# Hybrid decoder trunk on eight cores: residual stores and two projection loads at other steps, and a rearranged first stretch

## The chip, the cores and the metric

The kernel runs on all 8 cores of one Trainium2 chip. Each core computes one sequence of the batch and shares nothing with the others but the memory. The metric is the time on the device of the slowest core in microseconds. The engines of a core are TensorE (PE in the profile), VectorE (DVE), ScalarE (ACT), GpSimd (POOL) and SyncE (SP). Each has its own program and they meet at semaphores. GpSimd and SyncE issue the transfers.

## The reference

The trunk has 4 layers of width 1024 over 2048 positions for each of 8 sequences. In a layer one input projection feeds three groups of heads, and a gated MLP follows:

```python
for l in range(DEPTH):
    h = rmsnorm(x, attn_norm[l])
    q, k, v, g, gk_low, s5_u, rg_x, rg_gate = jnp.split(h @ w_in[l], splits, axis=-1)
    y_gla = gla_mixer(q, k, v, g, gk_low, w_gk_up[l], b_gk[l], gla_norm[l])   # chunks of 64, 4 heads
    y_s5 = rmsnorm(s5_mixer(s5_u, ...), s5_norm[l])                           # complex diagonal states
    y_rg = rmsnorm(rglru_mixer(rg_x, rg_gate, ...), rg_norm[l])               # gated recurrence, conv 4
    x = x + jnp.concatenate([y_gla, y_s5, y_rg], axis=-1) @ w_out[l]
    h = rmsnorm(x, mlp_norm[l])
    x = x + conv_ffn(h, w_up[l], mlp_conv_w[l], mlp_conv_b[l], w_down[l])     # D_FF = 2816, conv 3, gelu * gate
return rmsnorm(x, final_norm)
```

## The kernel before

**Tiles and slots.** A core's 2048 positions are cut into 4 tiles of 512, and with 4 layers this gives 16 blocks n = 0 to 15 (layer n // 4, tile n % 4). Activations lie transposed, channels on partitions. The work is staged in 17 slots t = -1 to 15. Slot t computes the MLP of block t and, beside it, the mixer of block n = t + 1. A slot has 30 steps s. In steps 0 to 21 TensorE multiplies up tile s (a `u` half and a `g` half, 8 matmuls each), in steps 22 to 29 the down tiles, 22 matmuls each. The mixer's products stand between them: gkl, u0, u1, rx0, rx1, rg0, rg1 in steps 0 to 3, the four v loads' products from step 4, the S5 input product H in step 5, q, k, g in steps 6 to 11, scores and attention products in 12 to 17, the output projection (`oproj`, op 0 to 7) in 22 to 25. The order in every engine is written out by hand. SyncE and GpSimd have no clock of their own: a step number there only gives the order in the queue, and an instruction goes out once those before it have, and once its semaphore is reached.

**Residual.** `XB[n % 2]` holds the residual of a block in fp32. VectorE adds the projection to it (('ad', i), steps 23 to 26), norms it (`norm2`, ('n2', k), steps 27 and 28) into `Af`, and adds the down tiles ('add', i) in steps 22 to 29. SyncE stores it to `xs` in four pieces of 512 KB, at steps 24, 26, 28 and 29 (line 1544), each after its second addition, and loads it back four blocks later. The input norm of the next layer is taken in `n1_square`, `n1_sum`, `n1_rstd`, `n1_apply`, stored to `hm`, and comes back as `Am` at step 26 (line 1514).

**Weights.** GpSimd's program loads all weights, and the transfer casts fp32 to bf16. `ring` has 4 buffers for up tiles (512 KB in bf16) and down tiles (704 KB); `ring_load` of tile q + 4 waits until tile q has been used. `mring` has 6 buffers for the mixer's tiles of 256 KB, each issued when its buffer's last user is done. The tiles rg0 and rg1 of block n + 1 are issued at step 25, behind op 4 and op 5. The S5 input goes out to `us` and comes back as `u4` in eight loads (lines 1498 and 1503, steps 2 and 3), and H waits for them.

**First stretch.** In slot -1 there is no MLP. Before it come constants (`constants`), the S5 powers (`small`, 26 short VectorE steps in a row with a wait between each), and the norm of x_d[0] into `Am`. The input norms of the other three tiles of layer 0 are computed beside the mixer of block 0: `pn_load`, `pn_square`, `pnorm` (ones matmuls), `pn_rstd`, `pn_apply`, then a store to `hm`. Norm 1 takes x_d[3] from `x3f`, norm 2 takes x_d[1] in `XB[1]`. `setup(0, ...)` builds the S5 matrices of layer 0 in scratch that is cleared first. Banks M0 to M3 of the 8 PSUM banks belong to the mixer, banks 0 to 3 to the MLP; slot -1 uses bank 0 only for norm sums and 2 and 3 for setup.

Of the kernel before, what the change touches and what calls it, by code (L numbers as in the profile page):

```python
# [67 lines left out]
def build_program():  # L68
# [98 lines left out]
    xcb = A_("xcb", [128, 2, 512], BF16)  # L167
    vtok = A_("vtok", [128, 4, 512], BF16)
# [16 lines left out]
    rx = tw  # L185
    x3f = at_("x3f", [128, 8, 512], F32, interm0)
# [45 lines left out]
    cst_dve = Steps(sem("cst_dve"), ['ones', 'e0', 'e1', 'e2', 'hpi', 'up', 'ln8', 'D0', 'gse', 'p0', 'p1', 'p2', 'p3', 'p4', 'p5', 'p6'])  # L232
    cst_act = Steps(sem("cst_act"), ['e', 'l', 'dt', 'eA', 'sn', 'cs'])
    cst_pool = Steps(sem("cst_pool"), ['E5'])
# [64 lines left out]
    SUT = lambda l: SU0 if l == 0 else SUn  # L299
    slots = range(-1, NB)  # L300
# [11 lines left out]
    def tensor_program(e):  # L312
# [108 lines left out]
        def mix(n, s):  # L421
            if s == 0:
# [157 lines left out]
        e.wait_ge(cb_l.h, cb_l.after(3))  # L580
        pnorm(0)
        for t in slots:
            n, b = t + 1, t % 4
            for s in range(NQ):
                q = t * NQ + s
                if t >= 0 and s < NJ:
                    if s == 0:
                        e.wait_ge(mx_dve.h, mx_dve.end(t))
# [31 lines left out]
                if n < NB:  # L620
# [8 lines left out]
                    if t < 0 and s in (3, 16):  # L629
                        pnorm(1 if s == 3 else 2)  # L630
# [5 lines left out]
    def scalar_program(e):  # L636
# [163 lines left out]
        def n1_square(t, i):  # L800
# [3 lines left out]
            elif i == 1 and t < 0:  # L804
# [16 lines left out]
        def pn_square(i):  # L821
            if i == 2:
                e.wait_ge(hs_l.h, hs_l.after(1))
            elif i == 1:
                e.wait_ge(pn_pe.h, pn_pe.at(0, 'o'))
# [6 lines left out]
        def pn_rstd(i):  # L832
            e.wait_ge(pn_pe.h, pn_pe.at(i, 'o'))
            exp_set()
            if i > 0:
                e.wait_ge(pn_dve.h, pn_dve.end(i - 1))
            pn_act.did(act(fcv[0][:], B(0), AF.Ln, bias=eps_of[1024]), i, 'ln')
            e.wait_ge(pn_act.h, pn_act.at(i, 'ln'))
            pn_act.did(act(fcv[0][:], fcv[0][:], AF.Exp, scale=-0.5), i, 'ex')
            gelu_set()  # L840
# [42 lines left out]
        cst_act.did(act(S0['tA'][:], S0['tA'][:], AF.Exp), 0, 'eA')  # L883
        e.preload_act_table(AF.Sin)
# [6 lines left out]
        pn_square(0)  # L891
        pn_rstd(0)
        for t in slots:
            n = t + 1
            for s in range(NQ):
# [14 lines left out]
                if s > NJ:  # L910
                    n1_square(t, s - NJ - 1)
                if n < NB:
# [12 lines left out]
    def vector_program(e):  # L925
# [23 lines left out]
        def constants():  # L949
# [7 lines left out]
            cst_dve.did(e.memset(gse[:], 0.0), 0, 'gse')  # L957
            e.wait_ge(pp_l.h, pp_l.after(1))
# [5 lines left out]
        def small():  # L964
# [6 lines left out]
            kr, ki = kap[:, 0, :], kap[:, 1, :]  # L971
# [11 lines left out]
            did(e.tensor_copy(out=th8[:], in_=S0['wf'][:, :, 8]))  # L983
            e.wait_ge(cst_act.h, cst_act.at(0, 'cs'))
# [18 lines left out]
        def setup(l, w):  # L1003
# [11 lines left out]
            if w == 'b':  # L1015
# [9 lines left out]
                e.wait_ge(su_pool.h, su_pool.at(l, 'Bw'))  # L1025
# [4 lines left out]
            elif w[0] == 'e':  # L1030
# [4 lines left out]
                if l == 0:  # L1035
                    e.wait_ge(cst_pool.h, cst_pool.end(0))
# [7 lines left out]
            elif w[0] == 'x':  # L1044
# [8 lines left out]
                e.wait_ge(su_pool.h, su_pool.at(l, 'X'))  # L1053
# [112 lines left out]
        def mix(n, s):  # L1166
# [88 lines left out]
            elif 23 <= s <= 26:  # L1255
# [4 lines left out]
                mx_dve.did(tt_(xv, xv, ps[:, M0:M0 + 2, :], ALU.add), n, ('ad', i))  # L1260
# [37 lines left out]
        def pn_apply(i):  # L1298
            e.wait_ge(pn_act.h, pn_act.end(i))
            for k in K8:  # L1300
                out, src = (Am if i == 0 else Af)[:, k, :], (x3f if i == 1 else XB[1])[:, k, :]
                pn_dve.did(stt_(out, src, pcol(0, PP_AN + k), fcv[0][:], ALU.mult, ALU.mult), i, k)
# [34 lines left out]
        pn_apply(0)  # L1337
        for w in ('b', 'xr', 'xi'):
            setup(0, w)
        for t in slots:  # L1340
            n = t + 1
            for s in range(NQ):
# [18 lines left out]
                if n < NB:  # L1361
# [4 lines left out]
                    if t < 0 and s in (12, 18):  # L1366
                        pn_apply(s // 6 - 1)
# [4 lines left out]
                if s >= 25:  # L1372
                    n1_sum(t, s - 24)
# [7 lines left out]
    def pool_program(e):  # L1381
# [26 lines left out]
        def clears(l):  # L1408
            if l > 0:
                e.wait_ge(mx_dve.h, mx_dve.at(4 * l - 1, ('fm', 1, 1)))  # L1410
            su_pool.did(e.memset(SUT(l)['Bw'][:], 0.0), l, 'Bw')
            su_pool.did(e.memset(SUT(l)['X'][:], 0.0), l, 'X')

# [6 lines left out]
        def mix(n, s):  # L1420
# [34 lines left out]
        for i, (out, c0, c1) in enumerate(((identb, CC_ID, CC_ID + 128), (maskb, CC_MASK, CC_MASK + 128), (segb, CC_SEG, CC_SEG + 1024))):  # L1455
            load(cb_l, out[:], cc_d[:, c0:c1])
        clears(0)
        cst_pool.did(e.memset(E5[:], 0.0), 0, 'E5')
# [174 lines left out]
```

## Time and profile before

| | us |
|---|---|
| median of 3 runs | 3110.87 (3108.62 to 3112.07) |
| profiled run | 3110.43 |
| its span, slowest core (core 5) | 3108.8 |
| spans of the eight cores | 3096.6 to 3108.8 |
| TensorE busy | 2880.8 (93%) |
| VectorE busy | 2140.7 (69%) |
| ScalarE busy | 1645.0 (53%) |
| GpSimd busy | 670.5 (22%) |
| moved by transfers | 507.7 MB, 163 GB/s |

The profile is one execution, seen on the slowest core unless another is named. All times count from the first instruction of the core. Busy TensorE is the sum of its matmul records, which are pipelined. The first up tile of slot 0 starts at 187.0, and the slots after that are 181 to 194 us long.

### The profile page before, as it was taken

The page shows a single profiled execution, that of the slowest core. Times are in us where ns is not written, and L with a number is a line of the kernel's source. Part 1 is how long each engine was busy: PE and PEld are TensorE (multiplying, and loading weights), DVE is VectorE, ACT ScalarE, POOL GpSimd, SP SyncE. Part 2 cuts the span into 40 slices and gives each one's busy share as a digit, 9 for nine tenths or more (in the row PEclk, how much of TensorE's full clock was granted, in tenths as well). Part 3 has the DMA queues.
Part 4 walks back from the last instruction along what each step waited for, and adds up shares of the span by engine and source line. Part 5 has one row for each costly group of instructions (what it writes and reads, how often), then busy time and mean ns, then how long its engine had stood idle before and what let it go on. Part 6 is the DMA issues. An engine that isn't in the chain of part 4 may idle for free.

```text
span 3108.8 us, 52410 instructions; the slowest of 8 cores (3096.6 to 3108.8 us)
## 1 busy us (share of the span) xinstructions
PE 2880.8 (93%) x17098; PEld 1301.4 (42%) x17098; DVE 2140.7 (69%) x3648; ACT 1645.0 (53%) x2441; POOL 670.5 (22%) x1196
## 2 busy tenths in 40 slices
PE   4479999999999999999999999999999999998998
PEld 1234444444444444444444444444444444443443
DVE  7667585688757667488775758668885766756664
ACT  6657364555636546364664636456463654735442
POOL 2212122131211212123121211213221121311210
PEclk9789999999999999999999999999999999999999
DMA  7679998989999899998989899898998989998887
GB/s 149 136 133 160 180 180 159 169 155 180 163 158 165 157 190 162 173 173 153 178 159 190 166 172 161 163 182 156 183 178 157 167 157 172 159 157 144 152 150 134
DMA packets 189045, 507.69 MB, mean 163 GB/s; under 512 B 52208, under 2 KB 58352, under 8 KB 182512
## 3 DMA queue, kind: packets, MB, share of 16 engines
q0 software_dynamic: 133488, 393.87, 78.5%
q1 hardware_dynamic: 55296, 110.49, 11.0%
q8 instruction: 146, 2.39, 0.3%
q14 instruction: 115, 0.94, 0.1%
HBM read 838.32 MB, written 53.48 MB: 287 GB/s over the span
## 4 chain that ended last, share of the span: by engine, by line
PE 64%; DVE 11%; DMA 10%; issue 6%; ACT 6%; SPq 2%; DVEq 0%; ACTq 0%; POOLq 0%
PE ps L314 64%; DMA ring<-w_up 5%; DMA u<-us 2%; ACT L650 2%; DVE fcv L935 2%; DMA us<-uT 2%; ACT fcv L638 2%; SPq L1487 1%; DVE interm L927 1%; ACT L653 1%; DVE sun_t L927 1%; DVE Pst L935 1%; DMA mring<-w_in 1%; ACT rstd L638 1%; DVE Af L935 1%
## 5 line engine op out<-in xcount | busy, mean ns | idle before, releaser
L314 PE MATMUL ps<-Af,ring 128*128 128x512 bf16 x5632 | 1298.3, 383 | 79.3 <-DVE interm L927 44.9
L314 PEld LDWEIGHTS ps<-Af,ring 128*128 128x128 bf16 x5632 | 533.6, 98 | 768.9 <-issue 179.8
L935 DVE SCALAR_TENSOR_TENSOR fcv<-ps,pp,fcv 128x511 f32<-128x511 f32 x704 | 523.9, 744 | 242.9 <-ACT cyb L869 240.9
L314 PE MATMUL ps<-Am,mring 128*128 128x512 bf16 x2816 | 648.5, 382 | 29.4 <-DVE Am L927 16.4
L314 PE MATMUL ps<-interm,ring 128*128 128x512 bf16 x2816 | 623.9, 379 | 1.9 <-DMA ring<-w_down 1.9
L638 ACT ACTIVATE fcv<-ps,pp 128x512 f32<-128x512 f32 x352 | 274.7, 780 | 493.9 <-PE ps L314 488.0
L1383 POOL DMA_DIRECT2D ring<-w_up x352 | 190.3, 541 | 1249.4 <-PE ps L314 1199.6
L927 DVE TENSOR_TENSOR XB<-XB,ps 128x512 f32<-128x512 f32 (+1 forms) x192 | 165.1, 865 | 395.3 <-PE ps L314 389.4
L314 PEld LDWEIGHTS ps<-Am,mring 128*128 128x128 bf16 x2816 | 274.4, 98 | 371.7 <-issue 50.7
L314 PEld LDWEIGHTS ps<-interm,ring 128*128 128x128 bf16 x2816 | 274.9, 98 | 331.7 <-issue 2.8
L638 ACT ACTIVATE fcv<-fcv 128x512 f32<-128x512 f32 x355 | 228.7, 644 | 40.7 <-DVE fcv L935 40.4
L927 DVE TENSOR_TENSOR interm<-fcv,ps 128x512 bf16<-128x512 f32 x352 | 238.5, 678 | 4.8 <-ACT fcv L638 4.8
L1383 POOL DMA_DIRECT2D mring<-w_in x288 | 152.3, 535 | 339.0 <-PE ps L314 327.5
L1383 POOL DMA_DIRECT2D ring<-w_down x128 | 67.7, 529 | 538.3 <-PE ps L314 538.3
L650 ACT ACT_TABLE_LOAD x141 | 180.9, 1283 | 2.6
L653 ACT ACT_TABLE_LOAD x133 | 170.6, 1283 | 4.3 <-PEq L69 1.1
L1418 POOL TENSOR_SCALAR Rb<-Pst,gsc 128x128 bf16<-128x128 f32 x224 | 133.1, 608 | 108.8 <-DVE Pst L935 107.4
L638 ACT ACTIVATE xc<-XB 128x1024 f32<-128x1024 f32 x32 | 33.8, 1057 | 212.9 <-DVE tw L927 118.9
L638 ACT ACTIVATE fcv<-XB 128x512 f32<-128x512 f32 x119 | 73.9, 621 | 119.7 <-DVE fcv L927 107.1
L314 PE MATMUL ps<-mring,Am 128*128 128x512 bf16 x512 | 121.4, 386 | 13.7 <-ACT vtok L657 8.7
L1383 POOL DMA_DIRECT2D mring<-w_out x128 | 67.8, 531 | 155.2 <-PE ps L314 135.6
L935 DVE SCALAR_TENSOR_TENSOR Af<-XB,pp,rstd 128x512 bf16<-128x512 f32 x128 | 87.5, 746 | 14.9 <-ACT rstd L638 13.9
(215 smaller groups left out, 2687.6 us busy)
## 6 DMA issues: line engine op xcount, KB each, us to landing
ring<-w_up POOLq DMA_DIRECT2D x352, 512.0 KB, 8.3
ring<-w_down POOLq DMA_DIRECT2D x128, 704.0 KB, 8.9
mring<-w_in POOLq DMA_DIRECT2D x288, 256.0 KB, 9.7
mring<-w_out POOLq DMA_DIRECT2D x128, 256.0 KB, 8.4
xs<-XB SPq DMA_DIRECT2D x48, 512.0 KB, 10.0
XB<-xs SPq DMA_DIRECT2D x12, 2048.0 KB, 12.2
Am<-hm SPq DMA_DIRECT2D x15, 1024.0 KB, 12.9
hm<-interm SPq DMA_DIRECT2D x13, 1024.0 KB, 12.1
```

The lines of the kernel that those rows point to most:

```text
L314: return e.matmul(out, lhsT=lhsT, rhs=rhs, start=start, stop=stop, skip_group_check=True, **kw)
L638: return e.activation(out=out, in_=in_, func=func, **kw)
L650: e.preload_act_table(AF.Gelu_apprx_tanh)
L653: e.preload_act_table_set("natural_log_exp_and_others")
L927: return e.tensor_tensor(out=out, in0=in0, in1=in1, op=op)
L935: return e.scalar_tensor_tensor(out=out, in0=in0, scalar=scalar, in1=in1, op0=op0, op1=op1)
L1383: e.dma_start(out=out, in_=in_).then_inc(sig.h, 16)
L1418: mx_pool.did(e.tensor_scalar(out=Rb[p][:, c, :], in0=src, scalar1=gsc[:, p, c:c + 1], scalar2=None, op0=ALU.mult), n, ('R', p, c))
L1487: e.dma_start(out=out, in_=in_).then_inc(sig.h, 16)
```

## The change

Seven edits. (1) SyncE: the four residual stores of slot t go to step 29 and to steps 0 and 1 of slot t + 1. (2) GpSimd: the loads of rg0 and rg1 go from step 25 to step 0 of the next slot. (3) TensorE: the first up tile waits for each norm2 multiplication by itself. (4) Constants: the clears of `Bw`, `X` and `E5` for layer 0 go from GpSimd to VectorE, the bf16 constants' loads go behind the first weights, and the waits follow. (5) Norm 0 is taken ahead of the sines, and `small` is cut in two, with the norm's multiplications between the parts. (6) Norm 2 (x_d[1]) is taken at steps 9 to 16 and norm 1's multiplications (x_d[3]) at steps 23 and 24, into a new tile `hst` laid over `vtok`, `qT`, `kT`. Norms keep their factors in separate `fcv` tiles. The first squares and sums of the next norm stand at steps 26 to 29 in slot -1. (7) The output projection of block 0 uses banks 0 and 1 beside M0 and M1.

```diff
+    hst = at_("hst", [128, 8, 512], BF16, o_vtok)
...
+    obank = lambda n, i: (0 if n == 0 and i // 2 % 2 else M0) + i % 2
...
@@ tensor: oproj, mix, slot start, pnorm
-                ins = mm(B(M0 + i % 2), wt('o%d' % i)[:, k, :], Am[:, k, :], k == 0, k == 7)
+                ins = mm(B(obank(n, i)), wt('o%d' % i)[:, k, :], Am[:, k, :], k == 0, k == 7)
...
+            if n == 0 and s == 1:
+                e.wait_ge(cb_l.h, cb_l.after(3))
...
-                    dve(n, ('ad', i))
+                    if n > 0 or i > 0:
+                        dve(n, ('ad', i if n > 0 else i - 1))
...
-        e.wait_ge(cb_l.h, cb_l.after(3))
...
-                        e.wait_ge(mx_dve.h, mx_dve.end(t))
...
+                            if s == 0 and hf == 0:
+                                e.wait_ge(mx_dve.h, mx_dve.at(t, ('n2', k)))
...
-                    if t < 0 and s in (3, 16):
+                    if t < 0 and s in (3, 10):
@@ scalar
+                elif n == 0:
+                    e.wait_ge(sm_dve.h, sm_dve.end(0))
                 mx_act.did(e.copy(out=gkl[:], in_=B(M0)), n, 'gkl')
...
         def pn_rstd(i):
+            if i > 0:
+                exp_set()
             e.wait_ge(pn_pe.h, pn_pe.at(i, 'o'))
-            exp_set()
+            pn_act.did(act(fcv[i][:], B(0), AF.Ln, bias=eps_of[1024]), i, 'ln')
+            e.wait_ge(pn_act.h, pn_act.at(i, 'ln'))
+            pn_act.did(act(fcv[i][:], fcv[i][:], AF.Exp, scale=-0.5), i, 'ex')
             if i > 0:
-                e.wait_ge(pn_dve.h, pn_dve.end(i - 1))
...
         cst_act.did(act(S0['tA'][:], S0['tA'][:], AF.Exp), 0, 'eA')
+        pn_square(0)
+        pn_rstd(0)
         e.preload_act_table(AF.Sin)
...
-        pn_square(0)
-        pn_rstd(0)
...
-                if s > NJ:
-                    n1_square(t, s - NJ - 1)
+                for i in ((s - NJ - 1,) if s > NJ and t >= 0 else range(2 * (s - 26), min(2 * s - 50, 7)) if s >= 26 else ()):
+                    n1_square(t, i)
...
-                    if t < 0 and s in (2, 15):
+                    if t < 0 and s in (2, 9):
                         pn_square(1 if s == 2 else 2)
-                    if t < 0 and s in (4, 18):
+                    if t < 0 and s in (4, 11):
                         pn_rstd(1 if s == 4 else 2)
@@ vector
+            cst_dve.did(e.memset(SU0['Bw'][:], 0.0), 0, 'Bw')
+            cst_dve.did(e.memset(SU0['X'][:], 0.0), 0, 'X')
+            cst_dve.did(e.memset(E5[:], 0.0), 0, 'E5')
...
+        def small_2():
+            ...
             e.wait_ge(cst_act.h, cst_act.at(0, 'cs'))
...
-                mx_dve.did(tt_(xv, xv, ps[:, M0:M0 + 2, :], ALU.add), n, ('ad', i))
+                ob = obank(n, 2 * i)
+                mx_dve.did(tt_(xv, xv, ps[:, ob:ob + 2, :], ALU.add), n, ('ad', i))
...
         pn_apply(0)
+        small_2()
...
-                    if t < 0 and s in (12, 18):
-                        pn_apply(s // 6 - 1)
+                    if t < 0 and s in (11, 13, 16):
+                        pn_apply(2, *{11: (0, 3), 13: (3, 5), 16: (5, 8)}[s])
+                    elif t < 0 and s in (23, 24):
+                        pn_apply(1, 4 * (s - 23), 4 * (s - 23) + 4)
...
-                if s >= 25:
-                    n1_sum(t, s - 24)
+                for i in ((s - 24,) if s >= 25 and t >= 0 else range(max(1, 2 * (s - 26)), min(2 * s - 50, 6)) if s >= 26 else ()):
+                    n1_sum(t, i)
@@ gpsimd
-            elif s in (24, 25, 26) and n + 1 < NB:
-                for i, w in enumerate({24: ('rx0', 'rx1'), 25: ('rg0', 'rg1'), 26: ('u0', 'u1')}[s]):
+            elif s in (24, 26) and n + 1 < NB:
+                for i, w in enumerate({24: ('rx0', 'rx1'), 26: ('u0', 'u1')}[s]):
                     tile_load(n + 1, w, (n, ('op', 2 * (s - 23) + i)))
+            elif s == 0 and n > 0:
+                tile_load(n, 'rg0', (n - 1, ('op', 4)))
+                tile_load(n, 'rg1', (n - 1, ('op', 5)))
-        clears(0)
-        cst_pool.did(e.memset(E5[:], 0.0), 0, 'E5')
         layer_loads(0)
         for w in ('u0', 'u1', 'rx0', 'rx1', 'rg0', 'rg1'):
             tile_load(0, w)
+        for i, (out, c0, c1) in enumerate(((identb, ...), (maskb, ...), (segb, ...))):
+            load(cb_l, out[:], cc_d[:, c0:c1])
@@ sync
-                if t < 0 and s in (13, 19):
-                    i = s // 6 - 1
-                    e.wait_ge(pn_dve.h, pn_dve.end(i))
-                    move(hs_l, hm_d[(0, 3, 1)[i]], Af[:])
-                    if i == 2:
+                if t < 0 and s in (16, 24):
+                    e.wait_ge(pn_dve.h, pn_dve.end(1 if s == 16 else 2))
+                    if s == 16:
                         pn_load(3)
-                if t >= 0 and l < 3 and s in (24, 26, 28, 29):
-                    i = (24, 26, 28, 29).index(s)
-                    e.wait_ge(ff_dve.h, ff_dve.at(t, ('add', 2 * i + 1)))
-                    move(xst_l, xs_d[t % 4][:, 2 * i:2 * i + 2, :], XB[t % 2][:, 2 * i:2 * i + 2, :])
+                        move(hs_l, hm_d[1], Af[:])
+                    else:
+                        move(hs_l, hm_d[3], hst[:])
+                if s == 29 and 0 <= t < 12:
+                    residual_store(t, 0)
+                elif s < 2 and 0 < t <= 12:
+                    for i in ((1,), (2, 3))[s]:
+                        residual_store(t - 1, i)
```

## Rows read from the trace of the kernel before

**Rows 1.** Waits of TensorE, core 6: us in total, times, longest us

```profile
PE ps L314 <- DMA ring<-w_up: 33.8, 10, 4.4
PE ps L314 <- DMA u<-us: 6.4, 6, 2.2
```

**Rows 2.** Waits of TensorE, core 0

```profile
PE ps L314 <- DMA u<-us: 36.9, 13, 10.1
PE ps L314 <- DMA ring<-w_up: 7.9, 5, 2.7
```

**Rows 3.** Waits of TensorE, core 5

```profile
PE ps L314 <- DMA ring<-w_up: 24.3, 10, 4.0
```

**Rows 4.** The chain of waits around the start of slot 1: start us, us, what

```profile
354.31 14.51 DMA ring<-w_up
```

**Rows 5.** Timeline of TensorE, first stretch: start us, us, what [idle before <-releaser]

```profile
117.44 0.40 PE L314 MATMUL ps<-qT,kT 64*128 64x128 bf16 x4 [4.56 <-DVE Pst L935]
...
128.40 3.62 PE L314 MATMUL ps<-Af,onesb 128*128 128x512 bf16 x8
...
152.33 6.08 PE L314 MATMUL ps<-Am,mring 128*128 128x512 bf16 x16 [16.43 <-DVE Am L927]
160.06 3.61 PE L314 MATMUL ps<-Am,mring 128*128 128x512 bf16 x16 [1.65 <-DVE XB L927]
...
187.00 3.57 PE L314 MATMUL ps<-Af,ring 128*128 128x512 bf16 x8 [8.03 <-DVE Af L935]
```

**Rows 6.** Timeline of VectorE, first stretch

```profile
1.16 0.17 DVE L950 MEMSET onesb<- 128x128 bf16 x1 [1.16 <-PEq L69]
...
1.56 0.93 DVE L956 MEMSET D<- 128x1040 f32 x1 [0.18 <-issue]
...
4.41 8.16 DVE L931 TENSOR_SCALAR pp<-pp 128x96 f32<-128x96 f32 x6 [1.88 <-DMA pp<-pp]
...
17.54 0.19 DVE L985 COPY mag<-s_tA 128x32 f32<-128x32 f32 x1 [0.42 <-ACT Pr L638]
...
26.65 5.39 DVE L935 SCALAR_TENSOR_TENSOR Am<-XB,pp,fcv 128x512 bf16<-128x512 f32 x8 [3.52 <-ACT fcv L638]
...
109.53 5.49 DVE L935 SCALAR_TENSOR_TENSOR Af<-x3f,pp,fcv 128x512 bf16<-128x512 f32 x8
...
142.74 5.39 DVE L935 SCALAR_TENSOR_TENSOR Af<-XB,pp,fcv 128x512 bf16<-128x512 f32 x8 [7.61 <-ACT fcv L638]
...
149.37 1.41 DVE L935 SCALAR_TENSOR_TENSOR tw<-ps,pp,grs 128x512 f32<-128x512 f32 x2
```

**Rows 7.** Timeline of ScalarE, first stretch

```profile
18.76 4.27 ACT L638 ACTIVATE Af<-XB 128x512 bf16<-128x512 f32 x8
...
97.57 1.06 ACT L638 ACTIVATE yS<-yS 128x1024 f32<-128x1024 f32 x1 [4.50 <-DVE yS L935]
...
137.57 1.06 ACT L638 ACTIVATE grs<-grs 128x1024 f32<-128x1024 f32 x1
```

**Rows 8.** DMA issues: count, KB each, median us to landing

```profile
XB<-x SPq DMA_DIRECT2D x4, 512.0 KB, 10.8
```

**Rows 9.** Timeline of SyncE's queue, first slots

```profile
2.44 2.87 SPq L1487 DMA_DIRECT2D XB<-x  x4
...
330.03 0.32 SPq L1487 DMA_DIRECT2D xs<-XB  x1
...
349.56 20.28 SPq L1487 DMA_DIRECT2D xs<-XB  x3
```

**Rows 10.** Page, DMA queues: packets, MB, share of 16 engines

```profile
q0 software_dynamic: 133488, 393.87, 78.5%
```

**Rows 11.** DMA issues between 388 and 389 us

```profile
mring<-w_in POOLq DMA_DIRECT2D x1, 256.0 KB, 9.4
```

**Rows 12.** Timeline of TensorE in slots 1 and 9

```profile
398.20 2.10 PE L314 MATMUL ps<-mring,Am 128*128 128x512 bf16 x9
...
1856.45 5.30 PE L314 MATMUL ps<-Af,ring 128*128 128x512 bf16 x16 [3.28 <-DMA ring<-w_up]
```

More of the change, by code:

```diff
@@ L167, in build_program @@
     xcb = A_("xcb", [128, 2, 512], BF16)
+    o_vtok = cur[0]
     vtok = A_("vtok", [128, 4, 512], BF16)
@@ L231, in build_program @@
     UPS = range(NJ)
-    cst_dve = Steps(sem("cst_dve"), ['ones', 'e0', 'e1', 'e2', 'hpi', 'up', 'ln8', 'D0', 'gse', 'p0', 'p1', 'p2', 'p3', 'p4', 'p5', 'p6'])
+    cst_dve = Steps(sem("cst_dve"), ['ones', 'e0', 'e1', 'e2', 'hpi', 'up', 'ln8', 'D0', 'gse', 'Bw', 'X', 'E5', 'p0', 'p1', 'p2', 'p3', 'p4', 'p5', 'p6'])
     cst_act = Steps(sem("cst_act"), ['e', 'l', 'dt', 'eA', 'sn', 'cs'])
-    cst_pool = Steps(sem("cst_pool"), ['E5'])
     sm_dve = Steps(sem("sm_dve"), list(range(26)))
@@ L803, in n1_square @@
                 e.wait_ge(n1_dve.h, n1_dve.at(t + 1, ('sum', i - 2)))
-            elif i == 1 and t < 0:
+            elif i == 0 and t < 0:
                 e.wait_ge(pn_dve.h, pn_dve.end(2))
@@ L821, in pn_square @@
         def pn_square(i):
-            if i == 2:
-                e.wait_ge(hs_l.h, hs_l.after(1))
-            elif i == 1:
-                e.wait_ge(pn_pe.h, pn_pe.at(0, 'o'))
+            if i > 0:
+                e.wait_ge(pn_pe.h, pn_pe.at(i - 1, 'o'))
             for k in K8:
@@ L970, in small @@
             lre, lim = lam[:, 0, :], lam[:, 1, :]
-            kr, ki = kap[:, 0, :], kap[:, 1, :]
             e.wait_ge(cst_l.h, cst_l.after(1))
@@ L983, in small, with did @@
             did(e.tensor_copy(out=th8[:], in_=S0['wf'][:, :, 8]))
+        def small_2():
+            def did(ins):
+                sm_dve.did(ins, 0, sm_dve.n)
+                e.wait_ge(sm_dve.h, sm_dve.n)
+            lre, lim = lam[:, 0, :], lam[:, 1, :]
+            kr, ki = kap[:, 0, :], kap[:, 1, :]
             e.wait_ge(cst_act.h, cst_act.at(0, 'cs'))
@@ L1024, in setup @@
                 did(tt_(Bb[:, 1], Bb[:, 1], T['w16'][:], ALU.add), 'b5')
-                e.wait_ge(su_pool.h, su_pool.at(l, 'Bw'))
+                if l > 0:
+                    e.wait_ge(su_pool.h, su_pool.at(l - 1, 'Bw'))
+                else:
+                    e.wait_ge(cst_dve.h, cst_dve.end(0))
                 for gl in range(2):
@@ L1034, in setup @@
                 ri = ('er', 'ei').index(w)
-                if l == 0:
-                    e.wait_ge(cst_pool.h, cst_pool.end(0))
                 if part != '1':
@@ L1052, in setup @@
                     did(tt_(a2, bb[1 - ri], pi_, ALU.mult), (w, 1))
-                e.wait_ge(su_pool.h, su_pool.at(l, 'X'))
+                if l > 0:
+                    e.wait_ge(su_pool.h, su_pool.at(l - 1, 'X'))
                 for gl in range(0 if part == '0' else 2):
@@ L1296, in n1_sum, with pn_apply @@
             n1_dve.did(tt_(fcv[2][:] if i < 6 else SQ[:, 4, :], fcv[2][:], fcv[1 - i % 2][:], ALU.add), t + 1, ('sum', i))
-        def pn_apply(i):
+        def pn_apply(i, lo=0, hi=8):
             e.wait_ge(pn_act.h, pn_act.end(i))
-            for k in K8:
-                out, src = (Am if i == 0 else Af)[:, k, :], (x3f if i == 1 else XB[1])[:, k, :]
-                pn_dve.did(stt_(out, src, pcol(0, PP_AN + k), fcv[0][:], ALU.mult, ALU.mult), i, k)
+            for k in range(lo, hi):
+                out, src = (Am, hst, Af)[i][:, k, :], (x3f if i == 1 else XB[1])[:, k, :]
+                pn_dve.did(stt_(out, src, pcol(0, PP_AN + k), fcv[i][:], ALU.mult, ALU.mult), (0, 2, 1)[i], k)
         def corrections(t):
@@ L1408, in clears @@
         def clears(l):
[L1409 to L1412, printed above, removed]
+            e.wait_ge(mx_dve.h, mx_dve.at(4 * l - 1, ('fm', 1, 1)))
+            su_pool.did(e.memset(SUT(l)['Bw'][:], 0.0), l - 1, 'Bw')
+            su_pool.did(e.memset(SUT(l)['X'][:], 0.0), l - 1, 'X')
         def states(n, p, lo, hi):
@@ L1450, in mix @@
                 tile_load(n, 'o7', (n, ('op', 1)))
-            elif s in (24, 25, 26) and n + 1 < NB:
-                for i, w in enumerate({24: ('rx0', 'rx1'), 25: ('rg0', 'rg1'), 26: ('u0', 'u1')}[s]):
+            elif s in (24, 26) and n + 1 < NB:
+                for i, w in enumerate({24: ('rx0', 'rx1'), 26: ('u0', 'u1')}[s]):
                     tile_load(n + 1, w, (n, ('op', 2 * (s - 23) + i)))
-        for i, (out, c0, c1) in enumerate(((identb, CC_ID, CC_ID + 128), (maskb, CC_MASK, CC_MASK + 128), (segb, CC_SEG, CC_SEG + 1024))):
-            load(cb_l, out[:], cc_d[:, c0:c1])
-        clears(0)
-        cst_pool.did(e.memset(E5[:], 0.0), 0, 'E5')
+            elif s == 0 and n > 0:
+                tile_load(n, 'rg0', (n - 1, ('op', 4)))
+                tile_load(n, 'rg1', (n - 1, ('op', 5)))
         layer_loads(0)
@@ L1461, in pool_program @@
             tile_load(0, w)
+        for i, (out, c0, c1) in enumerate(((identb, CC_ID, CC_ID + 128), (maskb, CC_MASK, CC_MASK + 128), (segb, CC_SEG, CC_SEG + 1024))):
+            load(cb_l, out[:], cc_d[:, c0:c1])
         for t in slots:
@@ L1494, in pn_load, with residual_store @@
                 move(px_l[i], x3f[:] if i == 1 else XB[1][:], x_d[(0, 3, 1, 2)[i]])
+        def residual_store(t, i):
+            e.wait_ge(ff_dve.h, ff_dve.at(t, ('add', 2 * i + 1)))
+            move(xst_l, xs_d[t % 4][:, 2 * i:2 * i + 2, :], XB[t % 2][:, 2 * i:2 * i + 2, :])
         def mix(n, s):
```

8 lines of the change are left out of this document (3 added, 5 removed).

## The prediction

> **What bounds the kernel now.** I read the waits of TensorE first, on three cores, then the chain of waits, then the first stretch engine by engine. The profiled run took 3110.4 us (span 3108.8), which is 0.4 us under the median of the runs, 3110.87. TensorE is busy almost everywhere after the first 187 us, so only two things can be gained: the thin first stretch, and the places where TensorE waits for a transfer.
>
> Those places are two in each slot. At the slot's start it waits for the first w_up tile, at the S5 input product for the u4 loads. The cores share this out differently: core 6 loses 33.8 us at the starts and 6.4 at u, core 0 loses 7.9 at the starts and 36.9 at u, and both sums are 40 to 45 [rows 1, 2]. Core 5, the slowest, loses 24.3 at ten starts, the longest 4.0 [rows 3]. So time won at a start tends to come back as a wait at u: the DMA work between the last down tiles and the u4 loads is what paces that part. In the chain of waits one w_up tile takes 14.5 us, issued at 354.3 and landed at 368.8 [rows 4], and its multiplication starts at once after it.
>
> In the first stretch TensorE has long gaps; the largest stands before the output projection, 16.4 us, with VectorE named [rows 5]. There VectorE itself waits 7.6 us for ScalarE and then makes eight multiplications of a prologue norm, 5.4 us, that nothing in this tile needs [rows 6].
>
> **Part by part, first stretch.** All times are on core 5.
>
> Clears. VectorE gets 2048 + 4096 + 4608 = 10,752 elements in a partition. Its clear of 1040 fp32 took 0.93 us, 0.89 ns an element, and its bf16 fill of 128 took 0.17, no faster for the narrow type [rows 6]. That gives 9.6 us from 2.5 on, until 12.1. Before, the six scalings of 96 elements stretched over 8.2 us and ended at 12.6 [rows 6]. A norm multiplication of 512 elements takes 0.7 us, so I give the six together 0.7: the next steps begin at 12.8 instead of 12.5. Bounds for the fills are 0 and 9.6 us; at the lower one nothing starts before 8 us, and then the x tiles decide. Cost: 0 to 0.3 us. The Trainium skill, "VectorE: DVE Perf Modes", section "Zero memsets can be issued as uint32 (trn2)", says a fill takes a cycle per element in any type, which the two fills bear out, and that zeros can be written as uint32, half the elements. By that the fills would cost about 5 us and end before 8 us; the x tiles, not the fills, would still set the next step, so the sum stays.
>
> Norm 0 ahead of the sines. The squares began at 18.8 and took 4.3 us [rows 7]; now they can begin after the exponential, near 14.7, and end at 19.0 if x is there. The fills no longer hold GpSimd's loads, so ten weight loads run beside the x tiles, whose four pieces were issued between 2.4 and 5.3 us and took 10.8 in the median [rows 8, 9]. So the last landed near 16; at half the bandwidth for the rest it comes up to 4.5 later, and squares end at 21.4. From squares to first multiplication were 26.65 - 23.03 = 3.6 us, one table load (1.3) is saved: 2.3. So the multiplications start at 21.3 to 23.7, and I take 23 (that the loads contend is the nearer case: the trace has both queues' loads out at once wherever they wait longest). They take 5.4, and then comes `small_2`, which used to run hidden in the wait, from 17.54 to 26.65 - 3.52 = 23.13, 5.6 us [rows 6]. VectorE goes on at 34.0 instead of 32.0. Cost +2.0, bounds +0.3 and +2.9. The gkl copy waits for the same point, about the time that it ran before. All of the setup, the convolution and what ScalarE does with it hang on VectorE here, so I carry the 2 us through.
>
> The x_d[3] norm leaves step 12: eight multiplications, 109.53 to 115.0 [rows 6], straight on the chain. The score products that follow waited 4.6 us for VectorE's P chain [rows 5]; the norm sums of the groups stand ahead of them and fill that gap, so I take -4.4; bounds -5.5 and -3.
>
> The x_d[1] norm moves earlier. Its squares, 4.3 us, go to ScalarE's idle 4.5 us before 97.57 [rows 7]; its eight multiplications go three, two and three into waits of VectorE at steps 11, 13 and 16. Its two table loads stand where ScalarE waits for g3. Cost +0.3; with all cover gone it would be 4.3 + 5.4. What goes at step 18 is larger. After: ScalarE's gated-norm exponential ends at 138.6 [rows 7]; VectorE then needed 2.96 us from 149.37 to TensorE's start at 152.33 [rows 5, 6], which gives 141.6. The ones matmuls of the moved norm, 3.6 us at 128.40 [rows 5], stood before the last attention products, and its squares before their inputs; 1.8 more (between 0 and 3.6) gives 139.9. So -12.4, with bounds -10.5 and -14.
>
> Four projection banks. Three of the four pairs waited 1.65 us for the bank [rows 5]; that is -4.9. Late next is VectorE, which now makes four multiplications (2.7 us) after each of the first two additions (1.2 us): pair ends at 6.1 and 9.7 us give additions to 11.4, multiplications to 14.1, third addition to 15.3, before the last pair's end at 16.9. It stays covered by 0.6 to 1.6 us; without cover it costs 1.
>
> Start of slot 0. TensorE waited until the eighth norm2 multiplication, 8.0 us [rows 5]; now it needs the first. It still ends only after the last one, so of its 3.6 us for eight matmuls 0.4 remain: -3.1. Two sums now stand between the halves instead of one, and they wait for squares after the table load: +1.5. Together -1.6.
>
> Sum of the first stretch: 2.0 - 4.4 + 0.3 - 12.4 - 4.9 - 1.6 = -21.0; with the bounds between -15 and -27.
>
> **Part by part, the slots.** SyncE's program has no clock but its semaphores. Three of the four stores were already issued from 349.56 on over 20.3 us, each when its addition was done, at the slot's end [rows 9]. Nothing waits between steps 29 and 2, so their new steps issue them at the same moments. Only the first moves, from 330.0 to behind the Am load, near 349.6, into the window in which the first w_up tile is late. The rg loads do move: from behind op 4 and 5 to after the slot's start, behind step 29's ring load on GpSimd. At 394 MB in 78.5% of 3108.8 us the software queue moves 161 GB/s [rows 10], so two 256 KB loads are 3.2 us less ahead of w_up 0. The store, 512 KB, gives up to 3.2 back by contention; I take half, so w_up 0 lands 1.6 us earlier. Queued behind the rg loads are now the fourth ring tile and v0 to v3. v3 was issued at 388.1, took 9.4 us and landed at 397.5 [rows 11]; its product starts at 398.2 [rows 12]. There is 0.7 us of slack. So what the start wins, v3 and u4 mostly take. What remains is that a long stall leaves slow matmuls: after 3.3 us of waiting 16 of them took 5.3 us instead of 3.6 [rows 5, 12]. I count -0.7 us for each of twelve slots and +2.7 for each of the last two, where the u wait reaches 10.1 us [rows 2] beside output stores and more load can only hurt: -3. Bounds: -15 (most starts free) and +20.
>
> By the Trainium skill, "DMA: Bandwidth & Descriptors", section "Queues, rings and completion order", each DMA engine takes turns between the queues that have work. By that rule w_up 0 would lose the whole share of the moved store as long as both queues are full, and the slots would bring nothing; the sum would be 3 us higher.
>
> Forecast: 3110.4 - 21 - 3 = 3086.4, so 3086 us.
>
> **Rivals.** (a) The starts come free and stay free: core 5 gets back its 24.3 us of waits and some 8 of slow matmuls. The other cores have less to win, core 0 7.9, so the slowest core would end near 3110 - 21 - 18 = 3071. For it: the stalls at the starts are real. Against: the two sums above. (b) The rg loads make v3 late: with 3.2 us more ahead of it and 0.7 slack, 2.5 us less what the u wait absorbs, 1.3 to 1.5 in each of 15 slots, +21: 3110, no change. For it: the slack. Against: the queue carries the same bytes, only in another order. (c) Slower: the software queue runs dry before the slot's start, so the two loads are new work afterwards, and the u4 loads, which share the engines, lose the same. Each slot then costs the whole 3.2 us, 15 of them 48, and 3089 + 48 = 3137. It decides where the u wait grows by over 1.4 us in a slot, since 15 of these outweigh the first stretch. Against: in the part before the start the w_up tile takes 14.5 us to land, no sign of an idle queue. (d) The first stretch doesn't shorten as said, as x comes late behind the weights and VectorE's multiplications in the projection delay the last addition: of 21 us some 8 remain, 3100.
>
> **How the numbers follow.** Chances: forecast 0.57, (a) 0.18, (b) 0.10, (c) 0.05, (d) 0.10. The range runs from 3066, below (a) for a warmer clock in the first stretch, to 3104, which takes in (d) and leaves out (b) and (c). 0.2% is 6.2 us, about what a measurement of this kernel can tell from no change. Faster: forecast, (a), (d) and a little of (b), 0.88. Same: most of (b), 0.07. Slower: (c), 0.05.
>
> **What would show it.** Right: the first up projection starts near 161 and the slot's second tile near 171; the gap before the output projection falls from 16.4 to about 6 us; no gap between its pairs; VectorE's setup starts at about 34; stores two to four issued at the same distance from the slot's start; waits for w_up fewer, for u and mring more, and their sum within 10 us of before. Wrong: norm multiplications of tile 0 after 25 us, waits at v3 of over 2 us in most slots, a sum of transfer waits that falls by 20 or rises by 20.

## The result and the profile after

The change made the kernel slower by 0.5%: the ratio of its times to those of the kernel before is 1.0051, with a 95% interval of 1.0028 to 1.0074, which puts it near 3110.87 x 1.0051 = 3127 us where 3086 was forecast. Two later measurements of the same kernel gave 1.0028 (1.0012 to 1.0045) and 1.0046 (1.0009 to 1.0084). Some executions are slowed on one die (four cores), whatever the kernel: the ratios leave them out (two experiments had too few others for a ratio), and "mean core" below is the mean over the cores of dies whose four cores all show a granted clock of 0.974 or more, against the same for the kernel before on that chip. A difference of mean cores is good to some 3 us either way, for first stretch only on chip A to 5. The profiled execution took 3115.0 us, 4.6 more than the one before.

The first stretch did what was forecast; the slots gave all of it back, and more. The end of the first up tile of slot 0, averaged over the eight cores, went from 192.5 to 172.2 us, so 20.3 were won by then. From there to the end of the span it went from 2911.3 to 2936.8, so 25.5 were lost over 15 slots.

From the page of the kernel after, core 1 (span; TensorE's busy time; software queue; the chain by line):

```profile
span 3113.2 us, 52517 instructions; the slowest of 8 cores (3104.8 to 3113.2 us)
...
PE 2890.1 (93%) x17098; PEld 1301.4 (42%) x17098; DVE 2143.7 (69%) x3651; ACT 1645.8 (53%) x2439; POOL 662.1 (21%) x1193
...
q0 software_dynamic: 133488, 393.87, 78.5%
...
PE ps L316 64%; DMA mring<-w_in 4%; SPq L1508 2%; DMA u<-us 2%; DMA us<-uT 2%; DVE fcv L940 2%; ACT L655 2%; ACT fcv L643 2%; DVE interm L932 2%; ACT L658 1%; DMA ring<-w_up 1%; DVE sun_t L932 1%; DVE Pst L940 1%; ACT rstd L643 1%; DVE PT L932 0%
```

Bytes and share of the software queue are those of [rows 10] to the digit. What changed is which load the chain runs through: w_in has 4% of it now and w_up 1%, where before (core 5) w_up had 5% and w_in 1%.

TensorE's waits for u and w_in before, core 5, beside the w_up line of [rows 3] (us in total, times, longest):

```profile
PE ps L314 <- DMA u<-us: 18.3, 6, 7.9
PE ps L314 <- DMA mring<-w_in: 6.4, 6, 3.0
```

The same after, cores 5, 0 and 6; they answer to [rows 1 to 3]:

```profile
core 5 of [0, 1, 2, 3, 4, 5, 6, 7], span 3108.8 us
...
PE ps L316 <- DMA mring<-w_in: 38.0, 14, 4.4
PE ps L316 <- DMA u<-us: 20.2, 8, 8.6
...
PE ps L316 <- DMA segb<-cc: 9.5, 1, 9.5
...
PE ps L316 <- DMA ring<-w_up: 4.4, 3, 1.9
...
core 0 of [0, 1, 2, 3, 4, 5, 6, 7], span 3108.8 us
...
PE ps L316 <- DMA mring<-w_in: 33.3, 14, 6.1
PE ps L316 <- DMA u<-us: 30.5, 10, 9.2
...
core 6 of [0, 1, 2, 3, 4, 5, 6, 7], span 3108.3 us
...
PE ps L316 <- DMA u<-us: 34.5, 13, 8.8
PE ps L316 <- DMA mring<-w_in: 32.3, 15, 4.4
```

The w_up waits went, on core 5 from 24.3 to 4.4 and on cores 0 and 6 to under 1 us. The u waits stayed, 20.8 us in the mean of the cores before and 26.9 after. A new line stands first or second among the waits for transfers on every core, 31 to 41 us for w_in in some 14 slots. It is the v product, which the next fence shows in slot 2.

The chain of waits around slot 2 after, core 5 (start us, us, what):

```profile
520.13 14.73 DMA ring<-w_up
...
535.21 18.96 PE ps L316 x92
...
554.26 13.55 DMA mring<-w_in
```

The load of v3, DMA issues between 554 and 555 us (count, KB, us to landing):

```profile
mring<-w_in POOLq DMA_DIRECT2D x1, 256.0 KB, 13.6
```

TensorE's timeline around the v product:

```profile
560.90 3.62 PE L316 MATMUL ps<-Af,ring 128*128 128x512 bf16 x16
567.95 6.56 PE L316 MATMUL ps<-mring,Am 128*128 128x512 bf16 x16 [3.44 <-DMA mring<-w_in]
```

And stretches of it (from:to, us, busy, granted clock, DMA share, GB/s):

```profile
561.00:568.00 7.00, 3.56 (x18) 0.94 1.07 167
567.90:574.50 6.60, 6.55 (x18) 0.54 1.12 199
```

The v products and the up products over the whole run, core 5, before and then after (count, busy us, mean ns, idle before):

```profile
L314 PE MATMUL ps<-mring,Am 128*128 128x512 bf16 x512 | 121.4, 386 | 13.7 <-ACT vtok L657 8.7 <-DMA mring<-w_in 5.0
L316 PE MATMUL ps<-mring,Am 128*128 128x512 bf16 x512 | 137.5, 424 | 44.2 <-DMA mring<-w_in 36.6 <-ACT vtok L662 7.6
...
L314 PE MATMUL ps<-Af,ring 128*128 128x512 bf16 x5632 | 1298.3, 383 | 79.3 <-DVE interm L927 44.9 <-DMA ring<-w_up 24.3 <-DVE Af L935 8.0
L316 PE MATMUL ps<-Af,ring 128*128 128x512 bf16 x5632 | 1291.2, 381 | 60.7 <-DVE interm L932 44.4 <-issue 4.6 <-DMA ring<-w_up 4.4
```

In [rows 4] the chain ran through w_up into the slot's start; now it runs on through w_in. v3 is still issued 19 us after the start, as in [rows 11], but takes 13.6 us instead of 9.4; the product waits 3.4. This stop costs nearly twice its length: the granted clock after it is 0.54, next to the 1.2 GHz level, and the 16 matmuls take 6.56 us instead of 3.62. For the whole run the group of these products, `ps<-mring,Am`, went on core 5 from 121.4 us busy to 137.5, while the up products took 7.1 less, 1298.3 to 1291.2. So core 5 waited 38.0 + 20.2 + 4.4 = 62.6 us against 24.3 + 18.3 + 6.4 = 49.0 before, 13.6 more, and lost 16.1 - 7.1 = 9.0 us to slow matmuls: 22.6 us, where its first stretch had won 21.3. Both its spans are 3108.8.

### The profile page after: what moved, and what is told of

It reads as the page before. It is cut to its first block, busy times and chain, and to the rows that moved or that the text cites. A ratio compares the mean times of both kernels' runs of the same rounds, so it can differ in the third digit from the quotient of the medians.

```text
span 3113.2 us, 52517 instructions; the slowest of 8 cores (3104.8 to 3113.2 us)
## 1 busy us (share of the span) xinstructions
PE 2890.1 (93%) x17098; PEld 1301.4 (42%) x17098; DVE 2143.7 (69%) x3651; ACT 1645.8 (53%) x2439; POOL 662.1 (21%) x1193
## 4 chain that ended last, share of the span: by engine, by line
PE 64%; DVE 11%; DMA 10%; ACT 6%; issue 6%; SPq 2%; DVEq 0%; ACTq 0%; POOLq 0%
PE ps L316 64%; DMA mring<-w_in 4%; SPq L1508 2%; DMA u<-us 2%; DMA us<-uT 2%; DVE fcv L940 2%; ACT L655 2%; ACT fcv L643 2%; DVE interm L932 2%; ACT L658 1%; DMA ring<-w_up 1%; DVE sun_t L932 1%; DVE Pst L940 1%; ACT rstd L643 1%; DVE PT L932 0%
## 5 line engine op out<-in xcount | busy, mean ns | idle before, releaser
L316 PE MATMUL ps<-mring,Am 128*128 128x512 bf16 x512 | 136.2, 421 | 45.4 <-DMA mring<-w_in 37.5
L316 PEld LDWEIGHTS ps<-mring,Am 128*128 128x128 bf16 x512 | 53.4, 106 | 121.9 <-issue 75.1
## 6 DMA issues: line engine op xcount, KB each, us to landing
XB<-xs SPq DMA_DIRECT2D x12, 2048.0 KB, 12.8
```

What stands on the lines that cost most here:

```text
L316: return e.matmul(out, lhsT=lhsT, rhs=rhs, start=start, stop=stop, skip_group_check=True, **kw)
```

## The experiments

Two things had to be told apart: whether the loads (`rg0`, `rg1`) or the stores do it, and for the loads whether they are new work where the queue had spare time before, or stand in the wrong place ahead of v3. The experiments ran on three chips, A, B and C, each beside the kernel before. Most runs are shown by an average over the 112 pairs of a core and a slot (slots 1 to 14) in their traces: gap at the slot's start, at the v product and at the u4 product, and the time from v3's issue to its landing, counted as in [rows 11]. "Slots part" is the time from the end of slot 0's first up tile to the span's end, mean of eight cores.

| kernel | start | v | u4 | sum | v3 lands after |
|---|---|---|---|---|---|
| before | 1.46 | 0.26 | 1.45 | 3.17 | 8.8 |
| changed | 0.13 | 2.38 | 1.87 | 4.38 | 12.4 |
| chip A: first stretch only | 1.74 | 0.30 | 1.64 | 3.68 | 9.1 |
| chip A: stores back | 0.23 | 2.74 | 1.53 | 4.50 | 12.8 |
| chip A: slots only | 0.15 | 3.09 | 1.66 | 4.90 | 13.1 |
| chip B: loads at step 28 | 0.08 | 1.85 | 1.71 | 3.64 | 11.6 |
| chip B: small loads, new place | 0.12 | 0.64 | 2.16 | 2.92 | 10.2 |
| chip B: small loads, old place | 0.38 | 0.14 | 1.97 | 2.49 | 8.8 |
| chip C: first stretch only | 1.47 | 0.31 | 1.38 | 3.16 | 8.8 |
| chip C: + stores | 0.62 | 0.31 | 2.31 | 3.24 | 9.4 |
| chip C: + loads | 0.11 | 2.22 | 1.74 | 4.07 | 12.2 |
| chip C: changed | 0.10 | 2.44 | 1.62 | 4.16 | 12.4 |

**First stretch only.** Both slot edits undone. This and the next three ran on chip A.

```
-            elif s in (24, 26) and n + 1 < NB:
-                for i, w in enumerate({24: ('rx0', 'rx1'), 26: ('u0', 'u1')}[s]):
+            elif s in (24, 25, 26) and n + 1 < NB:
+                for i, w in enumerate({24: ('rx0', 'rx1'), 25: ('rg0', 'rg1'), 26: ('u0', 'u1')}[s]):
...
-                if s == 29 and 0 <= t < 12:
-                    residual_store(t, 0)
...
+                if t >= 0 and l < 3 and s in (24, 26, 28, 29):
+                    i = (24, 26, 28, 29).index(s)
+                    residual_store(t, i)
```

> The changed kernel with the slots as they were: stores at steps 24, 26, 28 and 29 and the rg loads at step 25; the first stretch keeps all its edits. Theory L (the rg loads behind the slot's start cost the slots what the first stretch won): the first stretch keeps its 21 us, the waits for w_in of the mixer fall from about 38 back to 3 to 8 us, the waits for w_up come back to 8 to 34, and the time is 3088 to 3094, ratio to before about 0.993. Rival S (slots that start earlier or together collide more, whatever their order of loads): the gain is lost here too, ratio 0.998 to 1.005. Rival P (the eight single waits at the slot's start cost the slots): also about 1.000, since they stay in.

Measured: ratio 0.9944 (0.9923 to 0.9966). The first up tile of slot 0 ended at 174.4 us in the mean, 18 before that of before, and the w_up waits were back (5 to 32 us on the cores), those for w_in down to 3 to 7. The first stretch is worth its forecast, and the loss is in the slot edits. Rival S had the gain lost here too, and it isn't. The single waits of edit (3), rival P, are still in this kernel, so they are not the cause.

**Loads back.** Only `rg0`, `rg1` at step 25 again; the stores stay moved.

> The changed kernel with only the rg loads put back to step 25; the stores stay at their new steps. Theory L: within 3 us of the kernel with both put back, ratio 0.993 to 0.995, waits for w_in under 8 us. Rival M (the first store, now behind the Am load, pushes the first w_up tiles): 10 us or more slower than with both put back, with waits for w_up above 30 us on most cores.

Measured: no ratio. Its mean core took 3100.1 us against 3122.5, -22.4 (first stretch only: -24.9), so within the 3 us expected. The w_in waits, expected under 8, were 2 to 18 us on the cores.

**Stores back.** Only the stores at their old steps; the loads stay at the slot's start.

> The changed kernel with only the stores put back to steps 24, 26, 28 and 29; the rg loads stay at step 0 of the next slot. Theory L: like the changed kernel, ratio 1.000 to 1.005, waits for w_in of 30 us and more. Rival M: near the kernel with both put back, 0.993 to 0.996, waits for w_in under 15 us.

Measured: 0.9975 (0.9960 to 0.9990), under the 1.000 to 1.005 expected, and -4.9 us on the mean core. Some 20 us of the gain are gone with the loads alone; the w_in waits are 35 to 53 us on the cores.

**Slots only.** The kernel before with both slot edits.

> The kernel before with only the two slot edits: stores at steps 29, 0 and 1, rg loads at step 0 of the next slot; first stretch and slot start as before. Theory L: slower by about 20 us, ratio 1.006 to 1.008, the first up tile still at 187, waits for w_in above 30 us. Rival S: ratio 1.000 to 1.002, because the slots start as late as before.

Measured: 1.0070 (1.0049 to 1.0091), +20 us on the mean core. The slot edits lose without the first stretch too, so no interplay with it is needed. The traces give the same size both ways: the slots part is 2949.0 us here against 2925.4 for first stretch only on the same chip, 23.6 more, and the two slot edits on top of the first stretch cost 21.6 in the last series below.

**Changed again**, on chip B, beside the next three.

> The changed kernel itself, beside the others on one chip. From the four runs before: the first stretch gives 0.994, the rg loads cost 0.006 and the stores about 0.001, so theory L expects a ratio of 0.998 to 1.003, and undisturbed cores within 4 us of before. Rival D (the changed kernel is slower for a reason that no part shows alone): 1.005 and more here too, undisturbed cores over 8 us longer than before.

Measured: 1.0028 (1.0012 to 1.0045), +9.6 us on the mean core. The ratio is theory L's, the mean core rival D's (over 8 us), so this run does not decide between them.

**Loads at step 28**, before the slot's start but behind the loads of its first up tiles; stores at their old steps.

```
-            elif s == 0 and n > 0:
-                tile_load(n, 'rg0', (n - 1, ('op', 4)))
+            elif s == 28 and n + 1 < NB:
+                tile_load(n + 1, 'rg0', (n, ('op', 4)))
...
```

> Stores at their old steps, first stretch of the changed kernel, rg loads at step 28: behind the loads of the next slot's up tiles 0 and 1 and ahead of up tile 2, still 9 us before the slot's start. Theory L (what counts is that the queue has work before the start and that v3 has nothing more ahead of it): waits for w_in under 15 us as with the loads at step 25, waits for w_up halved, ratio 0.989 to 0.994. Rival W (any place behind up tile 0 makes v3 late, as the queue never catches up until then): waits for w_in of 25 us and more, ratio 0.997 to 1.002.

Measured: 0.9974 (0.9963 to 0.9985), -6.2 us on the mean core; 0.989 to 0.994 was expected. If only the place relative to the slot's start counted, this would have been near the first stretch alone; it isn't. Core 5, waits of TensorE:

```profile
PE ps L316 <- DMA mring<-w_in: 31.8, 15, 3.8
...
PE ps L316 <- DMA u<-us: 13.0, 7, 6.5
```

The v product is late in 15 slots here as well. What counts is that the two loads follow the first up tiles in the queue, as rival W had it, and go ahead of v3. The part of theory L that took the slot's start itself for what matters fell with this run.

**Small loads, new and old place.** From block 1 on `rg0`, `rg1` bring an eighth of their bytes, in the first run from the new place (all else as changed), in the second from step 25 (all else as first stretch only). The other seven eighths of these tiles are left out, so their products use stale weights and the results are of no use; only the times are.

```
+            if w[:2] == 'rg' and n > 0:
+                load(ml_l[UNIT[w][0]], wt(w)[:, 0:1, :], src[:, 0:1, :])
```

> The changed kernel, but the rg0 and rg1 loads of blocks 1 to 15 bring only an eighth of each tile (part of the weights is stale). Theory L: the load at step 0 then has nearly no size, so the waits for w_in fall from 38 to under 12 us and the time falls by some 20 us or more, ratio 0.985 to 0.992. Rival O (the place in GpSimd's program, two waits and two issues at the slot's start, costs the time): ratio as with the full loads, 0.998 to 1.003.

> The same eighth of the rg tiles, with loads and stores at their old steps. Theory L: what the loads cost at step 25 is small, a part of the waits for w_up; ratio 0.985 to 0.992, within 6 us of the small loads at step 0, and up to 10 us under the full loads at step 25. Rival N (bytes cost the same wherever they stand): over 20 us under the full loads at step 25, ratio below 0.986.

Measured: 0.9927 (0.9902 to 0.9952) for the new place, just above the 0.985 to 0.992 expected, and -21.6 us on the mean core; no ratio for the old place, whose mean core is -32.7. That is 11 us under the new place, where 6 at most were expected. TensorE's waits in the new place, core 5:

```profile
PE ps L316 <- DMA u<-us: 36.5, 13, 8.8
PE ps L316 <- DMA mring<-w_in: 4.8, 6, 1.2
```

With the order and every wait of the changed kernel, but 7/8 of the bytes of two loads gone, the w_in line falls to 4.8 us (5 to 15 over the cores): it is the bytes ahead of v3, not the issue or the waits of these loads, that rival O blames. Their price in the new place is 9.6 + 21.6 = 31 us, 2.1 in a slot. In the old place it is 32.7 less what the first stretch brings alone, 24.9 and 18.4 in two measurements on other chips, so 8 to 14 us, 0.5 to 1.0 in a slot. As an estimate, then, since the second price crosses chips: the same bytes cost two to four times as much behind the up tiles.

**Two by two on one chip.** Changed, first stretch only, loads back and stores back once more, together, on chip C, as the earlier ones had stood on different chips.

> The changed kernel, once more beside three parts of it on one chip, to have the four combinations of stores and rg loads side by side. Theory L, as the runs so far size it: the first stretch gives -21 to -25 us, the rg loads cost 20 to 31, the stores 0 to 5, so the ratio is 0.999 to 1.004.

> Loads and stores at their old steps, first stretch changed. Theory L: ratio 0.992 to 0.995. Rival C (on the chip where before ran longest it had more to win, on others the gain is given back in the slots): 0.997 to 1.000.

> Only the stores moved. Theory L: within 0.0015 of the kernel with neither moved. Rival M (the first store behind the Am load costs on its own): 0.003 or more above it.

> Only the rg loads moved. Theory L: 0.006 to 0.010 above the kernel with neither moved, that is 0.999 to 1.003, and within 0.002 of the changed kernel.

| | ratio | 95% | mean core | slots part |
|---|---|---|---|---|
| first stretch only | 0.9935 | 0.9893 to 0.9977 | -18.4 us | 2909.9 |
| + stores moved | 0.9957 | 0.9925 to 0.9990 | -16.3 | 2909.3 |
| + loads moved | 1.0010 | 0.9972 to 1.0048 | +2.3 | 2932.3 |
| both (changed) | 1.0046 | 1.0009 to 1.0084 | +12.0 | 2931.5 |

The loads cost 22 us in the traces, with the stores moved or not; in the timed runs they cost 20.7 with the stores in their old place and 28.3 with them moved. The sum from the traces closes. From first stretch only to loads moved v3 lands 3.4 us later (8.8 to 12.2). In the mean of the cores TensorE then waits 13.9 us more (26.9 more for w_in, 4.9 more for u, 14.9 less for w_up, 3.0 less elsewhere), and its matmuls take 7.8 us longer (v products 10.4 longer, up products 3.8 shorter): 21.7 of 22.4. The w_in waits of core 5 in these two traces:

```profile
PE ps L316 <- DMA mring<-w_in: 5.3, 5, 2.9
...
PE ps L316 <- DMA mring<-w_in: 25.0, 13, 3.1
```

Two expectations missed. Stores alone came 0.0022 above neither, between theory L's 0.0015 and rival M's 0.003. Loads alone came 0.0036 below the changed kernel, where 0.002 at most was expected. The intervals are wider than either difference.

The stores alone cost nothing that can be told: the traces show -0.6 us, the timed cores +2.1, within their error. The start gap falls by 0.85 us and the u4 gap rises by 0.93: the trade that the prediction read from [rows 1, 2]. The two DMA queues on core 5 in the 20 us ahead of slot 2, first stretch only and then with stores moved (packets, MB, share of 16 engines):

```profile
q0 software_dynamic: 809, 2.36, 73.2%
q1 hardware_dynamic: 432, 2.10, 31.1%
```

```profile
q0 software_dynamic: 621, 1.91, 61.2%
q1 hardware_dynamic: 562, 2.60, 43.8%
```

At this start SyncE's queue moved 0.50 MB more, one store, and the software queue 0.45 MB less. It is one start of many. In the mean of the starts of slots 1 to 11 on eight cores SyncE's queue moved 0.47 MB more in these 20 us and the software queue 0.22 less; in shares of the 16 engines' time that is 7.4 points more and 7.7 less. So the moved store takes its time on the engines from the weights. That agrees with the Trainium skill, "DMA: Bandwidth & Descriptors", section "Queues, rings and completion order", by which each DMA engine takes turns between queues that have work. But in the 20 us ahead of these, where the store had stood, the software queue moves 0.34 MB more. Together it is not behind, and w_up 0 lands 15.0 us after its issue instead of 16.7.

With the loads moved too, the timed cores put the stores at +10 us, the traces at -0.8. The intervals of the ratios overlap (1.0010 and 1.0046), and one trace of each can't settle it: whether the stores cost something beside the loads stays open.

**A better version.** First stretch only beats both kernels: 0.9944 and 0.9935, 17 to 20 us under before. It is the changed kernel without its two slot edits.

## Why the prediction missed, step by step

**The slots' term is the step that failed**: -3 was forecast; +25.5 came in the mean of the cores and +21.3 on core 5, beyond its upper bound of +20. The reading of slack was right: v3 had 0.7 us [rows 11, 12]. The length was right: 3.2 us more queue work ahead of it, and v3 lands 3.4 us later. The prediction's own sign of being wrong came too: v waits of over 2 us stand in 69 of 120 slots of the eight cores, 6 before. The prediction even had the outcome as rival (b), "1.3 to 1.5 in each of 15 slots, +21", and the loads alone cost 22.4. It gave it 0.10 because "the queue carries the same bytes, only in another order", and let "what the start wins, v3 and u4 mostly take" stand as a sum near nothing. That argument conserves the wrong thing. Work taken away where the queue was early wins nothing, and the same work put ahead of a load without slack is lost time, though the total is the same [rows 10]. The traces show how much was to be won: with the loads gone from before the start, w_up 0 lands 3.6 us before its first multiplication in the mean of slots 1 to 14 (1.4 in before), and no more than the 1.3 us of start gap could be won by that, while v3 then loses 2.1 and u4 0.4. The part of rival (c) that says that the loads are partly new work afterwards is thus true as well, but not its price of 3.2 a slot. What tipped the sum past (b) are the slow matmuls: the prediction had them as a gain at the start, and they moved to the v product and doubled, on core 5 16.1 us against 7.1. What the stores add to the 25.5 is open, as said above.

**Rival (a), starts free and stay free**: half of it came. The starts are nearly free (a gap of 0.13 us), and it is paid at the v product, 30 us into the slot.

**The stores**: right that their new steps hold nothing back but the first. SyncE's queue around slot 2 of the kernel after, core 5, answers to [rows 9]:

```profile
514.98 0.33 SPq L1508 DMA_DIRECT2D Am<-hm  x1
515.40 20.27 SPq L1508 DMA_DIRECT2D xs<-XB  x4
```

All four follow the Am load, over the 20.3 us that three took before. The prediction took "half" of the store's 3.2 us as lost to w_up 0, and by the rule of taking turns the whole of it. Neither came: with the stores moved and the loads not, w_up 0 lands 1.7 us sooner after its issue, and the start gap falls by 0.85. The prediction counted what the store takes in its new place and not what it frees in the old one.

**The first stretch came as forecast, -21.3 on core 5 against -21.0**, though not each piece for the reason given: up to the output projection 0.9 us more was won than forecast, at its banks and at the start of slot 0 0.4 and 0.3 less, and one time hit by luck (the first bullet). TensorE, VectorE and ScalarE after, core 5 (start, us, what, [idle before <-releaser]):

```profile
41.63 6.92 PE L316 MATMUL ps<-Am,mring 128*128 128x512 bf16 x24 [9.46 <-DMA segb<-cc]
...
114.17 0.40 PE L316 MATMUL ps<-qT,kT 64*128 64x128 bf16 x4
...
136.88 12.27 PE L316 MATMUL ps<-Am,mring 128*128 128x512 bf16 x48 [5.56 <-DVE Am L932]
149.36 1.89 PE L316 MATMUL ps<-Am,mring 128*128 128x512 bf16 x8 [0.21 <-DMA mring<-w_out]
152.39 1.89 PE L316 MATMUL ps<-Am,mring 128*128 128x512 bf16 x8 [1.15 <-DMA mring<-w_out]
...
161.76 2.57 PE L316 MATMUL ps<-Af,ring 128*128 128x512 bf16 x4 [2.57 <-DVE Af L940]
165.81 5.74 PE L316 MATMUL ps<-Af,ring 128*128 128x512 bf16 x12 [1.47 <-DVE Af L940]
```

```profile
2.90 1.76 DVE L963 MEMSET su_Bw<- 128x2048 bf16 x1 [0.38 <-issue]
5.47 3.47 DVE L964 MEMSET su_X<- 128x4096 bf16 x1 [0.80 <-issue]
9.85 3.90 DVE L965 MEMSET E<- 128x4608 bf16 x1 [0.91 <-issue]
13.66 0.52 DVE L936 TENSOR_SCALAR pp<-pp 128x96 f32<-128x96 f32 x6
...
22.78 5.39 DVE L940 SCALAR_TENSOR_TENSOR Am<-XB,pp,fcv 128x512 bf16<-128x512 f32 x8 [4.34 <-ACT fcv L643]
...
33.60 0.29 DVE L932 TENSOR_TENSOR su_Bb<-kap,bc 128x128 f32<-128x128 f32 x1 [0.17 <-DVE kap L932]
```

```profile
15.86 0.44 ACT L643 ACTIVATE s_tA<-s_tA 128x288 f32<-128x288 f32 x1 [8.59 <-DVE s_tA L932]
16.21 4.25 ACT L643 ACTIVATE Af<-XB 128x512 bf16<-128x512 f32 x8
...
94.47 4.26 ACT L643 ACTIVATE Af<-XB 128x512 bf16<-128x512 f32 x8
99.10 1.06 ACT L643 ACTIVATE yS<-yS 128x1024 f32<-128x1024 f32 x1 [0.36 <-DVE yS L940]
```

- Clears: 9.13 us where 9.6 were forecast, 0.85 ns an element in bf16, and three gaps of 2.1 us together, not foreseen. The six scalings took 0.52 us against 8.2 [rows 6]. That agrees with the Trainium skill, "VectorE: DVE Perf Modes", section "Zero memsets can be issued as uint32 (trn2)", in that bf16 fills ran no faster than fp32 ones. The prediction said that x and not the fills would set the next step; the timeline shows the opposite. ScalarE waited 8.6 us for VectorE's `s_tA`, whose chain starts after the fills, and then the eight squares ran in a row with x in place. Multiplications of tile 0 began at 22.78 (23 forecast) since the fills were later and x earlier than assumed: two misses that cancel, which is luck. What the uint32 form would bring here is then likely more than nothing; it wasn't tried.
- VectorE's setup began at 33.6 (34 forecast), 1.6 us later than before where 2.0 were counted.
- The second head's score product went from 117.44 [rows 5] to 114.17, 3.3 us, where 2.0 - 4.4 = -2.4 were forecast.
- The x_d[1] squares fit into ScalarE's idle 4.5 us before the yS step [rows 7], of which 0.36 is left, as forecast.
- Output projection: 136.88 after 152.33, -15.45, where 2.0 - 4.4 + 0.3 - 12.4 = -14.5 was the sum. The gap before it is 5.56 us ("about 6").
- Four banks: from 152.33 to the last pair's end at 174.2 it took 21.9 us, now 17.4: -4.5 of the -4.9. The waits for a bank are gone; the last weights come 0.21 and 1.15 us late instead.
- Start of slot 0: from that end to the end of the first up tile 18.6 us, now 17.3: -1.3 of the -1.6. TensorE starts after the first norm multiplications and stops once more for 1.47 us, which the forecast did not have.
- Not foreseen: TensorE waits 9.5 us at 41.6 for `segb`, whose load was put behind the first weights and took 33.4 us to land. It cost nothing, since VectorE's chain ran through it without a stop. The wait for it had stood at the program's start before.

## What to carry over

A load queue is a timetable: what a moved load costs is read from the slack of the transfers that it is then queued ahead of, and not from the queue's total, which does not change. If the next item has 0.7 us of slack and the moved bytes take 3.2, count the difference in every turn, plus the slow matmuls behind each new stop, and take off only what the freed place had as real waiting (here 1.3 us, not 3.2). An edit for a thin first stretch and one for the steady slots are measured apart, as the gain of one hid the loss of the other down to half a per cent.

## What was not expected

- A stop of 3.4 us costs almost as much again: the granted clock fell to 0.54 in the product after it, and it took 2.9 us longer. In the kernel before the same had stood at w_up [rows 12]. Not every stop costs that: over the run, mean of the cores, 30.2 us more of w_in waits came with v products 12.9 us longer.
- The same kernel before differs by chip more than the change does: its mean core took 3122.5, 3100.7 and 3099.6 us on three chips. Kernels on different chips are comparable only by their ratio to it.
- Timed and traced differences are not the same size. Between changed and first stretch only on one chip the timed cores show 30.4 us, the mean spans of the two traces 20.6. It stays open what the 10 us are.
